# Layer-norm sums over pairs of blocks in a two-layer diffusion backbone on eight cores: GpSimd adds, shorter lag, reordered VectorE

## The chip, the cores and the metric

The kernel runs on the 8 cores of one Trainium2 chip, as one program with other data on each core. The time is the device time of the slowest core in microseconds. Each core has TensorE (matmuls into PSUM), VectorE, ScalarE, GpSimd and SyncE with queues of their own; they wait for each other through semaphores.

## The reference, cut to what matters

Two layers, each of which ends its two halves in a layer norm over 1024 channels (`x = LN(alpha * x + gate1 * y)` behind the mixers, `x = LN(alpha * x + gate2 * ConvFFN(...))` behind the FFN):

```python
def _layer_norm(x, g, b):
    xf = x.astype(jnp.float32)
    mu = jnp.mean(xf, axis=-1, keepdims=True)
    var = jnp.mean(jnp.square(xf - mu), axis=-1, keepdims=True)
    y = (xf - mu) * lax.rsqrt(var + LN_EPS)
    return (y * g.astype(jnp.float32) + b.astype(jnp.float32)).astype(x.dtype)
```

Each core holds 1024 tokens of 1024 channels. The mixers are attention, a recurrent unit and a convolution module, merged and multiplied by `w_out`; the FFN has an up-projection to 2 x 2816 channels, a depthwise convolution, a gate and a down-projection.

## The kernel before, in words

**Layout.** x lies transposed in SBUF, `xT[128, 8, 1024]` in fp32: 8 blocks n of 128 channels on the partitions, the tokens in the columns. Work goes by halves of tokens th = 0, 1 (512 columns) and blocks n; `idx = th * 8 + n` counts the 16 pieces. Each engine has one program written out by hand, and its order is fixed: an engine that waits holds everything behind it. An event is a semaphore and a value; `grp` counts groups of matmuls, `by_dve` and `by_act` what VectorE and ScalarE have read from PSUM.

**The four stages that the change touches** are a projection with the layer norm behind it: tag "1" (`pe_out`, kind "out", 8 matmuls of 512 columns a piece) and tag "2" (`pe_dn`, kind "dn", 22 matmuls a piece), in each of the two layers. For piece idx:
- TensorE: the group of the projection; then, LN_LAG pieces later, `pe_sums`: a matmul of `onesb` with the bf16 copy of x (`cv2`) and one with its square (`sq2`), which add up the 8 blocks of a half in two PSUM banks. `cv2` and `sq2` have three buffers.
- VectorE, `dve_residual`: x += gate * projection from PSUM (the residual).
- ScalarE, `act_squares`: Square into `sq2` and Copy into `cv2`.
- When the 8 blocks of half 0 are summed, in the middle of half 1: `act_mean` (mean squared, mean), `dve_var`, `act_rstd` (Ln, then Exp of -0.5 times it: 1/std), and for each block c `dve_centre` (x -= mean), `dve_scale` (x *= 1/std), `act_h` (scale and shift to bf16, hT, the input of the next matmuls). `Z_AT[tag][n]` says how many blocks of half 0 are treated behind piece n of half 1. Half 1 follows behind the loop, with three centrings ahead.

The residual of piece 8 + n stands in VectorE's queue ahead of that piece's centrings and scalings, and behind those of the piece before.

**Around them.** In tag "2" of layer 0, `pe_dn` puts four groups of modulation matmuls (`pe_mod(l + 1, idx)`, 32 matmuls of one column) behind pieces 0 to 3; pieces 0 to 2 are computed but for their last two of 22 matmuls before the loop, so that their last matmuls follow each other closely. In layer 1 the first half of the result is transposed (`pe_yt`, 8 matmuls a tile of 128 tokens, two tiles behind piece 14 and two behind 15, all through banks 4 and 5) and copied out of PSUM by ScalarE (`act_yt`) and VectorE (`dve_yt`), then stored by SyncE's queue.

**Weights** stream through four slots. GpSimd issues the loads: `pool_use(name)` issues all tiles up to three behind `name`, and each first waits for the last matmul of the tile four before it in the list. Beside that GpSimd multiplies the FFN's gate (`gTc`) and builds taps. In the stages of the change it had only loads to issue.

Of the kernel before, what the change touches and what calls it, by code (L numbers as in the profile page):

```python
# [203 lines left out]
def build_program():  # L204
# [9 lines left out]
    def sb(name, shape, dt):  # L214
        return es.enter_context(nc.sbuf_tensor("sb_" + name, list(shape), dt))
# [47 lines left out]
    esink = sb("esink", [128, DEPTH, 8], F32)  # L263
    fin = sb("fin", [128, 32], F32)
    fint = sb("fint", [32, 128], F32)
    fcwf = sb("fcwf", [128, DEPTH, 2, 2, NFF], F32)
    attnT = sb("attnT", [128, 4, T], BF16)
    lruT = sb("lruT", [128, 4, T], BF16)
# [37 lines left out]
    def tsl(th):  # L306
        return slice(th * 512, (th + 1) * 512)
# [99 lines left out]
    def sig(name, step=1):  # L407
        sigs.append(Sig(es.enter_context(nc.semaphore(name)), step))
        return sigs[-1]
# [48 lines left out]
    cvo_ok = sig("cvo_ok")  # L458
    ln_act = sig("ln_act")
    ln_dve = sig("ln_dve")  # L460
    dnw_in = sig("dnw_in", 16)
    conf_ok = sig("conf_ok")
    m1_ok = sig("m1_ok")
# [16 lines left out]
    def PG(group):  # L480
        return psum[:, banks.of[group], :]
# [23 lines left out]
    BY_HALF = [(n, th) for th in range(2) for n in WIN_CHUNKS[:10]]  # L505
    IN_ORDER = (BY_TILE, BY_HALF)
    GATES = ((0, 0), (0, 1), (1, 1), (1, 0))
    LN_LAG = 3
    Z_AT = {"1": (0, 0, 0, 2, 1, 2, 1, 2), "2": (0, 0, 0, 2, 3, 3, 0, 0)}
    YT_AT = {14: (0, 1), 15: (2, 3)}  # L510


# [279 lines left out]
    def pe_sums(pe, l, tag, th, n):  # L792
        idx = th * 8 + n
        if n == 0:
            for q in range(2):
                pe_bank(pe, ("ln", l, tag, th, q), 4 + 2 * th + q)
        pe.wait_ge(consts, "ones")
        pe.wait_ge(ln_act, (l, tag, "copy", idx))
        pe.matmul(PG(("ln", l, tag, th, 0)), onesb[:, :], cv2[:, idx % 3, :], start=(n == 0), stop=(n == 7))
        pe.matmul(PG(("ln", l, tag, th, 1)), onesb[:, :], sq2[:, idx % 3, :], start=(n == 0),  # L800
                  stop=(n == 7)).then_inc(ln_sum, (l, tag, idx))

    def pe_out(pe, l):
        for idx in range(16 + LN_LAG):
# [106 lines left out]
    def act_squares(act, l, tag, kind, th, n):  # L911
        idx = th * 8 + n
        act.wait_ge(by_dve, (kind, l, n, th))
        if idx >= 3:
            act.wait_ge(ln_sum, (l, tag, idx - 3))
        act.activation(sq2[:, idx % 3, :], xT[:, n, tsl(th)], AF.Square).then_inc(ln_act, (l, tag, "sq", idx))
        act.activation(cv2[:, idx % 3, :], xT[:, n, tsl(th)], AF.Copy).then_inc(ln_act, (l, tag, "copy", idx))

    def act_mean(act, l, tag, th):
        ps = PG(("ln", l, tag, th, 0))  # L920
# [27 lines left out]
        act.activation(YT[tb][:, 0:512], PG(("yt", tb, 0)), AF.Copy).then_inc(by_act, ("yt", tb, 0))  # L948

    def act_proj_ln(act, l, tag, kind):  # L950
        for n in range(8):
            act_squares(act, l, tag, kind, 0, n)
        c = 0
        for n in range(8):
            act_squares(act, l, tag, kind, 1, n)
            if n + 8 == LN_LAG + 7:
                act_mean(act, l, tag, 0)
            if n + 8 == LN_LAG + 8:
                act_rstd(act, l, tag, 0)
            for k in range(Z_AT[tag][n]):  # L960
                act_h(act, l, tag, 0, c)
                c += 1
            if tag == "2" and l + 1 == DEPTH:
                for tb in YT_AT.get(n + 8, ()):
                    act_yt(act, tb)
        act_mean(act, l, tag, 1)
        act_rstd(act, l, tag, 1)
        for c in range(8):
            act_h(act, l, tag, 1, c)
# [489 lines left out]

    def dve_centre(dve, l, tag, th, c):  # L1460
        z = xT[:, c, tsl(th)]
        dve.wait_ge(ln_act, (l, tag, "copy", th * 8 + c))
        dve.wait_ge(by_act, ("ln", l, tag, th, 0))
        dve.tensor_tensor(z, z, mean2[:, th, :], ALU.subtract).then_inc(ln_dve, (l, tag, "sub", th, c))

# [10 lines left out]
    def dve_proj_ln(dve, l, kind, gcol, tag):  # L1476
        for n in range(8):
            dve_residual(dve, l, kind, gcol, n, 0)
            if tag == "2" and l + 1 < DEPTH and n == 4:
                dve_mod_a(dve, l + 1)  # L1480
        c = 0
        for n in range(8):
            dve_residual(dve, l, kind, gcol, n, 1)
            if n + 8 == LN_LAG + 7:
                dve_var(dve, l, tag, 0)
            for k in range(Z_AT[tag][n]):
                dve_centre(dve, l, tag, 0, c)
                dve_scale(dve, l, tag, 0, c)
                c += 1
            if tag == "2" and l + 1 == DEPTH:  # L1490
                for tb in YT_AT.get(n + 8, ()):
                    dve_yt(dve, tb)
        dve_var(dve, l, tag, 1)
        for c in range(3):
            dve_centre(dve, l, tag, 1, c)
        for c in range(8):
            dve_scale(dve, l, tag, 1, c)
            if c + 3 < 8:
                dve_centre(dve, l, tag, 1, c + 3)
# [70 lines left out]
    def pool_lru(pool, l):  # L1570
# [8 lines left out]
        pool_use(pool, ("fa", l, 2))  # L1579
        pool_use(pool, ("fa", l, 3))  # L1580

    def pool_program(pool):
        pool.tile = 0
        pool_weights(pool, NSLOT - 1)
# [8 lines left out]
        for l in range(DEPTH):  # L1593
            if l > 0:
                pool.wait_ge(grp, ("fin", l - 1))
            pool.dma_start(lruw[:], lruw_d[l]).then_inc(ld["lruw"], l)
            if l == 0:
                pool_use(pool, ("mod", 0, 3))
                pool.wait_ge(h_dve, (0, 0, 7, 1))
                pool.wait_ge(h_ok, (0, 0, H_ACT - 1, 1))  # L1600
            else:
                pool.wait_ge(h_ok, (l, 0, 7, 1))
            for e_ in range(2):
                pool.memset(cvaug[:, e_::2, :, 64 - 64 * e_:128 - 64 * e_], 1.0).then_inc(ones_ok, (l, "ctx", e_))
            for e_ in range(2):
                pool.memset(vaug[:, e_::2, :, 64 - 64 * e_:128 - 64 * e_], 1.0).then_inc(ones_ok, (l, "band", e_))
            pool.memset(xbpad[:, :, 0, 0:2], 0.0).then_inc(pads, (l, "xb", 0))
            pool.memset(xbpad[:, :, 3, SEG + 2:SEG + 3], 0.0).then_inc(pads, (l, "xb", 1))
            for i in range(2):
                pool.memset(urows[i][:, 0, 0:15], 0.0).then_inc(pads, (l, "u", 2 * i))  # L1610
                pool.memset(urows[i][:, 3, SEG + 15:SEG + 30], 0.0).then_inc(pads, (l, "u", 2 * i + 1))
            pool.memset(u4f[:, :, NSEG * UPP - 3:NSEG * UPP], 0.0).then_inc(pads, (l, "u4", 0))
            for i in range(16):
                ins = pool.tensor_scalar(lrudg[:, i, :], identb[:], V(l, "lcw", i, 1), ALU.mult)
            ins.then_inc(lrudg_ok, l)
            for g in range(2):
                for e_ in range(2):
                    pool.dma_start(cvaug[:, g * 2 + e_, :, e_ * 64:(e_ + 1) * 64],
                                   cv_d[l][:, g * 64:(g + 1) * 64].rearrange("(k p) n -> p k n", p=128)).then_inc(cv_in, l)
            for j in range(3):  # L1620
                pool_use(pool, ("win", l, j))
            pool_use(pool, ("mod", l, 4))
            for th in range(2):
                pool.wait_ge(by_act, ("tok", l, "v", th))
                for g in range(2):
                    for e_ in range(2):
                        ins = pool.tensor_copy(vaug[:, g * 2 + e_, th * 4:(th + 1) * 4, e_ * 64:(e_ + 1) * 64],
                                               vtok[:, th * 4:(th + 1) * 4, g * 64:(g + 1) * 64])
                ins.then_inc(vaug_ok, (l, th))
            for j in range(5, 12):  # L1630
                pool_use(pool, ("mod", l, j))
            pool_lru(pool, l)
            for n in range(8):
                pool_use(pool, ("mb", l, n))
            for j in range(2):
                pool_use(pool, ("out", l, j))
            for c in range(NFF):
                if c % 2 == 0:
                    pool_use(pool, ("up", l, c // 2))
                if c % 4 == 2 and c < 16:  # L1640
                    pool.wait_ge(by_dve, ("P", l, 15, 2))
                    pool.dma_start(dnw[:, c // 4, :, :], weight_source("dn", l, c // 4, NFF, 128, DN_OFF[(l, c // 4)])).then_inc(dnw_in, (l, c // 4))
                pool.wait_ge(gelu_ok, (l, c))
                pool.wait_ge(by_dve, ("up", l, c, 1))
                pool.tensor_tensor(gTc(c), vt[:, c % 2, :], gl[:, c % 2, :], ALU.mult).then_inc(gate_ok, (l, c))
            if l + 1 < DEPTH:
                for j in range(4):
                    pool_use(pool, ("mod", l + 1, j))
            for n in range(4, 8):
                pool_use(pool, ("dn", l, n))  # L1650


    def sp_program(sp):
# [284 lines left out]
```

## Time and profile before

| what | value |
|---|---|
| median of 3 runs | 1325.98 us (1325.54 to 1326.12) |
| the profiled execution | 1325.0 us, span of its slowest core 1323.3 us |
| spans of the 8 cores | 1317.1 to 1323.3 us |
| TensorE busy | 1166.5 us (88%) |
| VectorE, ScalarE, GpSimd busy | 823.7 us (62%), 699.0 us (53%), 210.6 us (16%) |
| chain that ended last | TensorE 72%, VectorE 11%, issue 6%, DMA 5%, ScalarE 5% |
| projection and layer norm, tag "1" | 384 to 440 us and 1005 to 1062 us |
| projection and layer norm, tag "2" | 599 to 690 us and 1222 to 1313 us |

The span runs from the first to the last instruction of the slowest core; the execution's time is 1.7 us more. Busy time is a sum over the execution; the chain is the work that ended last, followed back from the end, and tells what sets the time. A busy TensorE is not one at its peak, and idle time of an engine that nobody waits for costs nothing.

### The profile page before, as it was taken

What the parts mean: (1) busy time and instruction counts of PE and PEld (TensorE: products, weight loads), DVE (VectorE), ACT (ScalarE), POOL (GpSimd) and SP (SyncE); (2) the same over time, 40 slices, a digit from 0 to 9 for tenths busy, and PEclk for the clock granted to TensorE, in tenths of its full rate; (3) what the DMA queues carried; (4) which work ended last, traced back from release to release, by engine and by line L of the source; (5) the groups of instructions that cost most, each with busy time, mean ns of one, the idle gap of its engine ahead of it and who ended that gap; (6) DMA issues with size and microseconds to landing.
All of it is one profiled execution on the core that took longest, in us unless ns stands there. A gap on an engine that the chain in (4) does not pass through costs nothing.

```text
span 1323.3 us, 18896 instructions; the slowest of 8 cores (1317.1 to 1323.3 us)
## 1 busy us (share of the span) xinstructions
PE 1166.5 (88%) x6469; PEld 534.9 (40%) x6578; DVE 823.7 (62%) x1155; ACT 699.0 (53%) x842; POOL 210.6 (16%) x239
## 2 busy tenths in 40 slices
PE   3398869989997999999997987998999799999994
PEld 3243324434443344444443343443444234444443
DVE  2284866757645888871279675765754778876144
ACT  2127857756236665442363785784524666553254
POOL 1411010100000133340014101100000023333000
PEclk9598979989998999999999998999999889999997
DMA  9999933460973066667068991445195325643003
GB/s 213 157 137 231 146 55 62 101 124 1 182 169 64 7 112 107 99 84 120 0 112 106 240 157 36 89 87 108 24 207 121 64 35 105 114 80 66 0 1 127
DMA packets 66892, 134.00 MB, mean 101 GB/s; under 512 B 11568, under 2 KB 46960, under 8 KB 62960
## 3 DMA queue, kind: packets, MB, share of 16 engines
q0 software_dynamic: 45328, 94.51, 45.4%
q1 hardware_dynamic: 21472, 38.28, 10.0%
q8 instruction: 55, 0.90, 0.3%
q14 instruction: 37, 0.30, 0.1%
HBM read 203.22 MB, written 14.71 MB: 165 GB/s over the span
## 4 chain that ended last, share of the span: by engine, by line
PE 72%; DVE 11%; issue 6%; DMA 5%; ACT 5%; DVEq 0%; ACTq 0%; POOLq 0%
PE ps L135 71%; DVE sb_xT L144 4%; ACT sb_arena L141 3%; DMA sb_wsl<-w_in_ext 3%; DVE sb_arena L144 2%; DMA sb_wsl<-w_mod 1%; ACT L141 1%; DVE sb_arena L156 1%; DVE sb_arena L162 1%; DVE sb_xT L150 1%; DMA sb_wsl<-wts 1%; DVE sb_arena L150 1%; PE ps L138 1%; DVE sb_arena L159 1%; DVE sb_arena L147 0%
## 5 line engine op out<-in xcount | busy, mean ns | idle before, releaser
L135 PE MATMUL ps<-sb_hT,sb_wsl 128*128 128x512 bf16 x2690 | 620.2, 385 | 29.7 <-DMA sb_wsl<-w_in_ext 9.7
L135 PEld LDWEIGHTS ps<-sb_hT,sb_wsl 128*128 128x128 bf16 x2752 | 271.4, 99 | 366.5 <-issue 55.8
L150 DVE SCALAR_TENSOR_TENSOR sb_arena<-ps,sb_vecs,sb_arena 128x1020 f32<-128x1020 f32 x176 | 220.2, 1273 | 50.4 <-ACT sb_arena L141 50.1
L141 ACT ACTIVATE sb_arena<-ps,sb_vecs 128x1024 f32<-128x1024 f32 x104 | 123.5, 1189 | 160.6 <-PE ps L135 77.1
L141 ACT ACTIVATE sb_arena<-sb_xT 128x512 bf16<-128x512 f32 x128 | 73.3, 621 | 131.4 <-DVE sb_xT L150 113.6
L135 PE MATMUL ps<-sb_arena 128*128 128x512 bf16 (+7 forms) x591 | 115.6, 339 | 17.9 <-DVE sb_arena L156 12.2
L141 ACT ACTIVATE sb_arena<-ps,sb_hbm 128x512 f32<-128x512 f32 x96 | 65.6, 688 | 117.5 <-PE ps L135 111.6
L150 DVE SCALAR_TENSOR_TENSOR sb_xT<-ps,sb_der,sb_xT 128x512 f32<-128x512 f32 x64 | 47.8, 749 | 127.7 <-PE ps L135 122.7
L168 POOL DMA_DIRECT2D sb_wsl<-wts x63 | 35.1, 557 | 512.9 <-PE ps L135 512.7
L144 DVE TENSOR_TENSOR sb_xT<-sb_xT,sb_arena 128x512 f32<-128x512 f32 x160 | 103.7, 686 | 20.7 <-ACT sb_arena L141 14.1
L141 ACT ACTIVATE sb_arena<-ps 128x512 f32<-128x512 f32 (+4 forms) x140 | 87.3, 643 | 46.7 <-PE ps L135 37.8
L141 ACT ACTIVATE sb_arena<-sb_arena 128x1024 bf16<-128x1024 f32 (+2 forms) x88 | 84.5, 972 | 9.8 <-DVE sb_xT L150 4.5
L150 DVE SCALAR_TENSOR_TENSOR sb_arena<-sb_arena,ps 128x512 f32<-128x512 f32 x64 | 43.8, 685 | 68.5 <-PE ps L135 68.5
L141 ACT ACTIVATE sb_arena<-ps,sb_ctxb 128x1024 bf16<-128x1024 f32 x64 | 71.3, 1114 | 23.4 <-PE ps L135 22.9
L135 PE MATMUL ps<-sb_arena,sb_onesb 128*128 128x512 bf16 x157 | 49.0, 407 | 24.4 <-ACT sb_arena L141 15.3
L135 PEld LDWEIGHTS ps<-sb_arena 128*128 128x128 bf16 (+1 forms) x608 | 37.7, 95 | 80.8 <-issue 74.1
L135 PE MATMUL ps<-sb_arena,sb_wsl 128*128 128x512 bf16 x282 | 67.7, 379 | 0.0
L144 DVE TENSOR_TENSOR sb_arena<-sb_arena 128x1024 f32<-128x1024 f32 (+2 forms) x60 | 58.0, 975 | 14.6 <-ACT sb_arena L141 12.4
L162 DVE RECIPROCAL sb_arena<-sb_arena 128x512 f32<-128x512 f32 x16 | 53.7, 3353 | 0.5
L135 PE MATMUL ps<-sb_lruT,sb_wsl 128*128 128x512 bf16 x189 | 49.4, 384 | 3.5 <-DMA sb_wsl<-wts 1.9
L135 PE MATMUL ps<-sb_confT,sb_wsl 128*128 128x512 bf16 x186 | 48.5, 384 | 4.5 <-ACT sb_confT L141 4.2
L147 DVE TENSOR_SCALAR sb_arena<-ps,sb_esink 64x512 f32<-64x512 f32 x32 | 24.0, 750 | 45.3 <-PE ps L135 44.4
(113 smaller groups left out, 1239.1 us busy)
## 6 DMA issues: line engine op xcount, KB each, us to landing
sb_wsl<-wts POOLq DMA_DIRECT2D x30, 1024.0 KB, 9.7
sb_wsl<-w_mod POOLq DMA_DIRECT2D x24, 1024.0 KB, 19.3
sb_wsl<-wts POOLq DMA_DIRECT2D x24, 768.0 KB, 11.1
sb_upad<-sb_confT SPq DMA_DIRECT2D x128, 71.3 KB, 2.4
xk<-sb_xT SPq DMA_DIRECT2D x16, 512.0 KB, 19.8
sb_xT<-xk SPq DMA_DIRECT2D x16, 512.0 KB, 13.0
sb_arena<-wts POOLq DMA_DIRECT2D x8, 704.0 KB, 13.0
sb_wsl<-wts POOLq DMA_DIRECT2D x8, 704.0 KB, 7.9
```

Of the source, the lines that this page charges most:

```text
L135: return Ins(self.e and self.e.matmul(out, lhsT, rhs, start=start, stop=stop))
L138: return Ins(self.e and self.e.transpose(out=out, in_=in_, identity=identity))
L141: return Ins(self.e and self.e.activation(out=out, in_=in_, func=func, **kw))
L144: return Ins(self.e and self.e.tensor_tensor(out=out, in0=in0, in1=in1, op=op))
L147: return Ins(self.e and self.e.tensor_scalar(out=out, in0=in0, scalar1=scalar1, scalar2=scalar2, op0=op0, op1=op1))
L150: return Ins(self.e and self.e.scalar_tensor_tensor(out=out, in0=in0, scalar=scalar, in1=in1, op0=op0, op1=op1))
L156: return Ins(self.e and self.e.tensor_copy(out=out, in_=in_))
L159: return Ins(self.e and self.e.stream_shuffle(out=out, in_=in_, mask=mask))
L162: return Ins(self.e and self.e.reciprocal(out=out, in_=in_))
L168: return Ins(self.e and self.e.dma_start(out=out, in_=in_))
```

## The change

The layer norms of x are summed otherwise, in all four stages:
- Copies: ScalarE's 16 copies of a stage are gone. GpSimd adds two neighbouring blocks of fp32 x into a bf16 `cv2` (`pool_pair`, 8 per stage), and TensorE sums these (4 per half instead of 8). Squares stay as they were, one per block, and now come first.
- Lag: sums are issued two pieces behind instead of three. What is tied to the lag (mean, var and 1/std of half 0) moves one piece ahead, and the mean goes in front of that piece's square.
- Order on VectorE: `Z_AT` spreads half 0's blocks from one piece earlier on; two centrings (`CEN`) go behind var at once, and behind each scaling goes the centring of the block after next.
- Table: a Ln of one column (`lnwarm`) at the head of `act_proj_ln`, ahead of the squares.
- GpSimd's queue: in tag "1" the adds stand around the load of `("out", l, 1)`; in tag "2" they stand behind the loads up to `("dn", l, 4)`, with those of dn 5 to 7 between the adds of half 1.

```diff
@@ -505,8 +508,9 @@
     BY_HALF = [(n, th) for th in range(2) for n in WIN_CHUNKS[:10]]
     IN_ORDER = (BY_TILE, BY_HALF)
     GATES = ((0, 0), (0, 1), (1, 1), (1, 0))
-    LN_LAG = 3
-    Z_AT = {"1": (0, 0, 0, 2, 1, 2, 1, 2), "2": (0, 0, 0, 2, 3, 3, 0, 0)}
+    LN_LAG = 2
+    Z_AT = {"1": (0, 0, 1, 1, 2, 1, 2, 1), "2": (0, 0, 2, 3, 3, 0, 0, 0)}
+    CEN = 2
     YT_AT = {14: (0, 1), 15: (2, 3)}
 
 
@@ -795,10 +799,12 @@
             for q in range(2):
                 pe_bank(pe, ("ln", l, tag, th, q), 4 + 2 * th + q)
         pe.wait_ge(consts, "ones")
-        pe.wait_ge(ln_act, (l, tag, "copy", idx))
-        pe.matmul(PG(("ln", l, tag, th, 0)), onesb[:, :], cv2[:, idx % 3, :], start=(n == 0), stop=(n == 7))
-        pe.matmul(PG(("ln", l, tag, th, 1)), onesb[:, :], sq2[:, idx % 3, :], start=(n == 0),
-                  stop=(n == 7)).then_inc(ln_sum, (l, tag, idx))
+        pe.wait_ge(ln_act, (l, tag, "sq", idx))
+        ins = pe.matmul(PG(("ln", l, tag, th, 1)), onesb[:, :], sq2[:, idx % 3, :], start=(n == 0), stop=(n == 7))
+        if n % 2 == 1:
+            pe.wait_ge(ln_pool, (l, tag, "pair", idx // 2))
+            ins = pe.matmul(PG(("ln", l, tag, th, 0)), onesb[:, :], cv2[:, (idx // 2) % 3, :], start=(n == 1), stop=(n == 7))
+        ins.then_inc(ln_sum, (l, tag, idx))
 
     def pe_out(pe, l):
         for idx in range(16 + LN_LAG):
@@ -914,7 +920,6 @@
         if idx >= 3:
             act.wait_ge(ln_sum, (l, tag, idx - 3))
         act.activation(sq2[:, idx % 3, :], xT[:, n, tsl(th)], AF.Square).then_inc(ln_act, (l, tag, "sq", idx))
-        act.activation(cv2[:, idx % 3, :], xT[:, n, tsl(th)], AF.Copy).then_inc(ln_act, (l, tag, "copy", idx))
 
     def act_mean(act, l, tag, th):
         ps = PG(("ln", l, tag, th, 0))
@@ -948,14 +953,16 @@
         act.activation(YT[tb][:, 0:512], PG(("yt", tb, 0)), AF.Copy).then_inc(by_act, ("yt", tb, 0))
 
     def act_proj_ln(act, l, tag, kind):
+        act.wait_ge(consts, "ones")
+        act.activation(lnwarm[:, :], onesb[:, 0:1], AF.Ln).then_inc(warm, (l, tag))
         for n in range(8):
             act_squares(act, l, tag, kind, 0, n)
         c = 0
         for n in range(8):
+            if n + 8 == LN_LAG + 7:
+                act_mean(act, l, tag, 0)
             act_squares(act, l, tag, kind, 1, n)
             if n + 8 == LN_LAG + 7:
-                act_mean(act, l, tag, 0)
-            if n + 8 == LN_LAG + 8:
                 act_rstd(act, l, tag, 0)
             for k in range(Z_AT[tag][n]):
                 act_h(act, l, tag, 0, c)
@@ -1459,7 +1466,6 @@
 
     def dve_centre(dve, l, tag, th, c):
         z = xT[:, c, tsl(th)]
-        dve.wait_ge(ln_act, (l, tag, "copy", th * 8 + c))
         dve.wait_ge(by_act, ("ln", l, tag, th, 0))
         dve.tensor_tensor(z, z, mean2[:, th, :], ALU.subtract).then_inc(ln_dve, (l, tag, "sub", th, c))
 
@@ -1483,9 +1489,12 @@
             dve_residual(dve, l, kind, gcol, n, 1)
             if n + 8 == LN_LAG + 7:
                 dve_var(dve, l, tag, 0)
+                for k in range(CEN):
+                    dve_centre(dve, l, tag, 0, k)
             for k in range(Z_AT[tag][n]):
-                dve_centre(dve, l, tag, 0, c)
                 dve_scale(dve, l, tag, 0, c)
+                if c + CEN < 8:
+                    dve_centre(dve, l, tag, 0, c + CEN)
                 c += 1
             if tag == "2" and l + 1 == DEPTH:
                 for tb in YT_AT.get(n + 8, ()):
@@ -1578,6 +1587,24 @@
         pool_taps(pool, l, 3)
         pool_use(pool, ("fa", l, 2))
         pool_use(pool, ("fa", l, 3))
+
+    def pool_pair(pool, l, tag, kind, th, p):
+        i = th * 4 + p
+        pool.wait_ge(by_dve, (kind, l, 2 * p + 1, th))
+        if i >= 3:
+            pool.wait_ge(ln_sum, (l, tag, 2 * (i - 3) + 1))
+        pool.tensor_tensor(cv2[:, i % 3, :], xT[:, 2 * p, tsl(th)], xT[:, 2 * p + 1, tsl(th)], ALU.add).then_inc(ln_pool, (l, tag, "pair", i))
+
+    def pool_proj_ln(pool, l, tag, kind, use):
+        for p in range(4):
+            pool_pair(pool, l, tag, kind, 0, p)
+        for p in range(2):
+            pool_pair(pool, l, tag, kind, 1, p)
+        for name in use[:-1]:
+            pool_use(pool, name)
+        pool_pair(pool, l, tag, kind, 1, 2)
+        pool_use(pool, use[-1])
+        pool_pair(pool, l, tag, kind, 1, 3)
 
     def pool_program(pool):
         pool.tile = 0
@@ -1632,8 +1659,8 @@
             pool_lru(pool, l)
             for n in range(8):
                 pool_use(pool, ("mb", l, n))
-            for j in range(2):
-                pool_use(pool, ("out", l, j))
+            pool_use(pool, ("out", l, 0))
+            pool_proj_ln(pool, l, "1", "out", (("out", l, 1),))
             for c in range(NFF):
                 if c % 2 == 0:
                     pool_use(pool, ("up", l, c // 2))
@@ -1646,8 +1673,8 @@
             if l + 1 < DEPTH:
                 for j in range(4):
                     pool_use(pool, ("mod", l + 1, j))
-            for n in range(4, 8):
-                pool_use(pool, ("dn", l, n))
+            pool_use(pool, ("dn", l, 4))
+            pool_proj_ln(pool, l, "2", "dn", (("dn", l, 5), ("dn", l, 6), ("dn", l, 7)))
 
 
     def sp_program(sp):
```

## Rows read from the trace of the kernel before

**Rows 1.** The profile's page, its chain that ended last, by engine.

```profile
PE 72%; DVE 11%; issue 6%; DMA 5%; ACT 5%; DVEq 0%; ACTq 0%; POOLq 0%
```

**Rows 2.** The chain in order of time: start us, us, what.

```profile
439.14 0.82 ACT sb_hT L141
```

**Rows 3.** Stretch's length; busy PE, PEld, DVE, ACT, POOL; granted clock; DMA share; GB/s.

```profile
416.70:427.40 10.70, 3.47 (x9) 0.70 (x10) 10.07 (x17) 9.08 (x14) 0.53 (x1) 0.64 0.53 99
```

**Rows 4.** Timeline, layer 0, tag "1": start, us, engine, instruction, count, idle before.

```profile
383.72 6.85 PE L135 MATMUL ps<-sb_arena,sb_wsl 128*128 128x512 bf16 x31
...
385.73 0.75 DVE L150 SCALAR_TENSOR_TENSOR sb_xT<-ps,sb_der,sb_xT 128x512 f32<-128x512 f32 x1
386.57 1.15 ACT L141 ACTIVATE sb_arena<-sb_xT 128x512 bf16<-128x512 f32 x2 [2.77 <-DVE sb_xT L150]
...
410.05 0.59 PE L135 MATMUL ps<-sb_arena,sb_onesb 128*128 128x512 bf16 x2
...
411.97 1.28 ACT L141 ACT_TABLE_LOAD   x1
...
413.26 1.35 ACT L141 ACTIVATE sb_arena<-sb_arena 128x512 f32<-128x512 f32 x2
...
424.36 0.74 DVE L150 SCALAR_TENSOR_TENSOR sb_xT<-ps,sb_der,sb_xT 128x512 f32<-128x512 f32 x1
...
427.35 8.75 PE L135 MATMUL ps<-sb_hT,sb_wsl 128*128 128x512 bf16 x33
...
428.72 1.06 ACT L141 ACTIVATE sb_arena<-ps 128x512 f32<-128x512 f32 x2
...
430.54 9.71 DVE L144 TENSOR_TENSOR sb_xT<-sb_xT,sb_arena 128x512 f32<-128x512 f32 x16
430.72 1.35 ACT L141 ACTIVATE sb_arena<-sb_arena 128x512 f32<-128x512 f32 x2 [0.94 <-DVE sb_arena L147]
```

**Rows 5.** Timeline, layer 0, end of the attention, GpSimd and VectorE.

```profile
173.75 1.91 POOL L144 TENSOR_TENSOR sb_arena<-sb_stk,sb_vecs 128x1024 bf16<-128x1024 f32 x1 [1.64 <-PE ps L135]
173.88 2.33 DVE L144 TENSOR_TENSOR sb_attnT<-sb_arena 128x512 bf16<-128x512 f32 x1 [0.17 <-DVE sb_arena L162]
...
175.62 2.35 POOL L144 TENSOR_TENSOR sb_confT<-sb_stk,sb_vecs 128x1024 bf16<-128x1024 f32 x1
```

**Rows 6.** Groups of VectorE instructions, shapes apart.

```profile
L144 DVE TENSOR_TENSOR sb_xT<-sb_xT,sb_arena 128x512 f32<-128x512 f32 x160 | 103.7, 686 | 20.7 <-ACT sb_arena L141 14.1 <-DVE sb_arena L150 0.5
```

**Rows 7.** Timeline, one step of the FFN.

```profile
580.48 1.05 ACT L141 ACTIVATE sb_arena<-sb_arena 128x1024 bf16<-128x1024 f32 x1
581.73 2.13 POOL L144 TENSOR_TENSOR sb_upad<-sb_arena 128x1024 bf16<-128x1024 f32 x1 [4.77 <-ACT sb_arena L141]
...
582.90 1.27 DVE L150 SCALAR_TENSOR_TENSOR sb_arena<-ps,sb_vecs,sb_arena 128x1020 f32<-128x1020 f32 x1
```

**Rows 8.** Timeline, layer 0, tag "2".

```profile
608.90 0.53 POOL L168 DMA_DIRECT2D sb_wsl<-wts  x1 [5.02 <-PE ps L135]
...
610.74 1.86 PE L135 MATMUL ps<-sb_lruT,sb_wsl 128*128 128x512 bf16 x4 [1.93 <-DMA sb_wsl<-wts]
...
675.32 1.15 ACT L141 ACTIVATE sb_arena<-sb_xT 128x512 bf16<-128x512 f32 x2 [2.98 <-PE ps L135]
...
676.62 0.59 PE L135 MATMUL ps<-sb_arena,sb_onesb 128*128 128x512 bf16 x2 [1.00 <-ACT sb_arena L141]
...
677.30 1.08 ACT L141 ACTIVATE sb_arena<-ps 128x512 f32<-128x512 f32 x2 [0.83 <-PE ps L135]
```

**Rows 9.** Timeline, layer 1, tag "2".

```profile
1222.02 1.46 PE L135 MATMUL ps<-sb_arena 128*128 128x512 bf16 x6
...
1285.05 0.59 PE L135 MATMUL ps<-sb_arena,sb_onesb 128*128 128x512 bf16 x2
...
1287.61 1.06 PE L138 MATMUL ps<-sb_ident,sb_xT 128*128 128x128 f32 x8 [1.97 <-ACT sb_xT L141]
...
1290.30 0.81 PE L135 MATMUL ps<-sb_lruT,sb_wsl 128*128 128x512 bf16 x3
```

More of the change, by code:

```diff
@@ L265, in build_program @@
     fint = sb("fint", [32, 128], F32)
+    lnwarm = sb("lnwarm", [128, 1], F32)
     fcwf = sb("fcwf", [128, DEPTH, 2, 2, NFF], F32)
@@ L460, in build_program @@
     ln_dve = sig("ln_dve")
+    ln_pool = sig("ln_pool")
+    warm = sig("warm")
     dnw_in = sig("dnw_in", 16)
```

## The prediction

> **What bounds the kernel now.** I read the page's chain first: TensorE carries 72% of it, VectorE 11% [rows 1]. So one long TensorE stream is broken at a few places. The chain in order of time puts four of these where the change works, the layer norms behind the output projection (tag "1", near 416 to 440 and 1038 to 1062 us) and behind the FFN's down-projection (tag "2", near 674 and 1285 to 1313); in the first, VectorE's work and a last h at 439.14 stand between two TensorE stretches [rows 2]. Of that one I asked for the windows: up to 416.7 TensorE is full; then it is busy 3.47 of 10.7 us at a granted clock of 0.64, while VectorE (10.07) and ScalarE (9.08) are full [rows 3]. The timeline says why. Take t0 = 383.72, the projection's first matmul. 122 matmuls stand between t0 and the pair of sums at 410.05, so one costs m = 26.33/122 = 0.2158 us; the last of 16 groups ends, by the code's order, at t0 + 152m = 416.5 [rows 4]. Yet its residual runs at 424.36 and the mean of the half at 428.72, t0 + 45.0, because VectorE got the first half's 1/std only at 414.6 and then alternates with ScalarE's squares, copies and h [rows 4]. From there 11.25 us run to the end of the last h at 439.97, paced by 16 multiplications and subtractions in a row (9.71 us) [rows 2, 4].
>
> **Tag "1", worked out from t0.** Names: E_k is the end of output group k, R_k its residual, which starts 0.28 behind E_k (385.73 against t0 + 8m) and lasts 0.75 [rows 4]; I take 0.67 to the next instruction when others follow, as ends overlap.
> - Removed: 16 copies on ScalarE, each half of a 1.15 us pair [rows 4], and 8 of 32 sum matmuls. By the code's order E_k becomes m(8(k+1) + (k−2) + floor((k−2)/2)): E9 = 19.4, E11 = 23.5, E13 = 27.6, E14 = 29.8, E15 = 31.7 instead of 32.8. The sums of block 7 end at 92m = 19.9; they ended at 104m = 22.4.
> - The mean starts 0.25 behind the last sum (677.30 against 676.62 + 2m) [rows 8], at 20.1; from mean to VectorE's first centring pass 1.82 us and to the end of Exp 3.35 (428.72, 430.54, 430.72 + 1.35) [rows 4]. So centring starts at 22.0 and 1/std is there at 23.5. It was at 413.26 + 1.35 − t0 = 30.9, with 1.28 of table load in front [rows 4]. The early load falls into ScalarE's idle 2.77 us before the first square [rows 4]; uncovered it would cost 1.3 there, and that square has two whole groups before its sum.
> - GpSimd's add. The trace has none of f32 and f32 in 512 columns. Nearest: its product of 1024 columns took 2.13 us [rows 7]; half is 1.07, which I take; the ends are 1.07 and, if the time does not shrink with the columns, 2.13. It starts 0.2 behind its releaser (581.73 against 580.48 + 1.05) [rows 7], and TensorE follows 0.15 behind what it waits for (676.62 against 675.32 + 1.15) [rows 8]. In the first half of tokens pair p is due two groups after R_(2p+1): 19m + m − 1.03 − 0.35 = 2.9 us of room, so nothing waits.
> - The lock. At 173.75 GpSimd multiplied for 1.91 us; the VectorE multiplication that started at 173.88, both inputs in SBUF, took 2.33 [rows 5] against a mean of 686 ns for 512 columns of f32 [rows 6]: it stood until GpSimd was done. The next GpSimd product, started while VectorE worked, took 2.35 instead of 1.91, so it stood 0.44 [rows 5]. A VectorE instruction that reads PSUM and one SBUF tensor ran its 1.27 us inside a GpSimd product [rows 7]. So an add stops centrings and scalings, not residuals. In the second half three of four adds meet them. By 0.61 us each (9.71/16): centres 0, 1 to 23.2; R10 to 23.9; scale 0, centre 2 to 25.1; R11 to 25.8; scale 1 to 26.4, add to 27.5, centre 3 to 28.1; R12 to 28.8; four to 31.2; R13 to 31.9; scale 4 to 32.5, add to 33.6, centre 6 to 34.2; R14 to 34.9; three to 36.7; R15 to 37.45; scale 7 to 38.05, add to 39.1. The sum matmul at 39.25 at the low clock ends at 39.7, the mean starts at 39.95 instead of 45.0. Gain 5.05 us; the 11.25 behind it stay. Block 11's pair is ready at 27.65 against E13 = 27.6: no wait to speak of.
> - Bounds: with a free lock VectorE finishes R15 at 35.25 and the mean starts at 37.3, gain 7.7. If pair (1,0)'s add stops VectorE too (1.07) and a meeting costs another 0.44: gain 5.05 − 1.5 = 3.5. The clock was at 0.64 on average in the gap, below its upper level of 2.4 GHz [rows 3]; TensorE still idles 5 to 8 us there, so I keep its slow restart. If it stayed up, 1.6 us more per stage: 33 matmuls from 427.35 took 8.75 where 33m are 7.1 [rows 4].
> The Trainium skill, "SBUF — State Buffer", § Who interferes with whom, says that a VectorE instruction with two SBUF inputs and a GpSimd instruction that reads SBUF exclude each other for a whole instruction; the trace agrees, with the 2.33 us. By "GPSIMD Engine Reference", § 3, a two-input add of 2048 fp32 columns takes 4497 ns, which as an estimate is 1.12 us for 512; with it each tag "1" stage would gain 4.9.
>
> **Queues.** In tag "1" the load of up tile 2 now stands behind pair (1,1) and that of tile 3 behind (1,3): issue some 3 and 6 us later. They are read two and three tiles (13.8 us each, 64 × m) into the FFN: hidden. In tag "2" of layer 0 the adds stand behind the load of ("dn",7), issued at 608.90 when ("mod",3) ends; the add of pair 0 can only follow at 609.6 to 610.7. TensorE's sums of block 1 stand ahead of ("dn",4), which waits for its own load until 610.74 anyway [rows 8]. Left: one to two matmuls and a wake, 0.3 us.
>
> **Tag "2".** Groups of 22 matmuls (4.75 us) leave VectorE time; the table load was hidden already. Layer 0: five sum matmuls fewer ahead of the last group's end, 1.1 us; behind it the sums ran from 676.62 for 2m, and the mean comes 0.25 earlier (one matmul behind the add instead of two behind the copy) [rows 8]. Less the 0.3: gain 1.0. Layer 1: the first three groups end 2m apart, from 1222.45 to 1223.32 [rows 9], so with a lag of two block 0's sum is asked for at 1223.3, while its residual ends at 1222.45 + 1.03 = 1223.5 and its square at 1224.2: a new wait of 0.9. Four sum matmuls fewer give it back. In step 14 TensorE waited 1.97 us for the first half's h before transposing; from the end of group 14 at 1285.05 to group 15 at 1290.30 pass 5.25 us [rows 9]. The h are now two steps ahead; left are the square in front of ScalarE's copy (until 1.7), the copy (2.25), the second tile's transposes: 3.45. Gain 1.8. In step 15 one copy fewer stands in front of ScalarE's output copy (0.6) and of six sum matmuls behind the transposes three are gone (0.6): 1.1, since one moves ahead. Together 2.8.
>
> **Sum.** 2 × 5.05 + 1.0 + 2.8 = 13.9 us. The profiled execution took 1325.0 us with a span of 1323.3; it would take 1311.1. The three runs' median is 1.0 above it: 1325.98 − 13.9 = 1312.1.
>
> **The rivals.**
> - *Free lock* (1306.8): GpSimd's adds slip between VectorE's instructions. 2 × 7.7 + 3.8 = 19.2. For it: the second product stood only 0.44. Against: 173.88. 18%.
> - *Dear adds* (1318): the add takes 2.13, or every add stops VectorE for a wait and an add. In tag "1" two adds stop VectorE and a third stands before the mean: each further us costs 3; 1.07 more costs 3.2 per stage, about 1 in each tag "2". 13.9 − 8.4 = 5.5 up to 10.8 us of gain, 1320.5 to 1315. 20%.
> - *Little moves* (within 0.2%): in tag "1" the second half's start stays where it is, as VectorE loses to adds what it wins by the earlier 1/std; in tag "2" only the sum matmuls (1.1 + 0.9) less the new waits (1.2) remain: 0.8, 1325.2. 5%. That the warm-up doesn't move the load belongs here: 1.3 us per tag "1" stage lost alone, or with Ln and Exp in two loads 1.28 on each step, some 10 us. Against it: one load served Ln, Exp and the squares behind them [rows 4].
> - *Slower*: an add over 3 us. It holds VectorE twice and the mean once in each tag "1" stage and passes its 2.9 us of room, so 1.07 + 13.9/8 = 2.8 us is where the gain is used up, and at 3.2 the kernel is 0.2% slower; at 4 us, 1335. Nothing in the rows of 2.13 for double the columns speaks for it. 5%.
> My forecast has the rest, 52%.
>
> **How the numbers follow.** The likeliest is 1312. The range takes in the free lock at its foot and the dear adds up to 1319.5: 1305 to 1319.5; outside are the last two and the ends of the others, below 2 in 10. The likeliest one's own is 1309 to 1315 (the clock, 0.3 us at each wake). 0.2% is 2.65 us, about what a measurement of this kernel can tell from no change. Faster: 0.52 + 0.18 + 0.20 = 0.90; same 0.05; slower 0.05.
>
> **What the changed profile would show.** GpSimd adds of 128x512, mean near 1.1 us; a table load before the first square; 1/std of the first half 7 us earlier against the projection's start; centrings or scalings of over 1.2 us beside pairs (1,1) and (1,2); the mean of the second half 40 us behind t0; TensorE's 1.97 us wait at the first transposes gone; a wait of 0.9 in front of the first sum of layer 1's tag "2". It would be wrong if the adds take over 2 us, if TensorE waits for GpSimd within the projection, or if residuals too are held by adds.

## The result and the profile after

Against the kernel before on the same chips the change gives 0.9891 of the time (95% interval 0.9871 to 0.9910), 14.5 us of 1326, so 1311.5 us; timed again beside two variants, 0.9907 (0.9848 to 0.9966). The prediction was 1312. In many executions one half of the chip ran at a lower clock, with every kernel; ratios leave these executions out, and the intervals below are read on cores that ran at the usual clock.

The clearest reading is a table of intervals, each from a row of the timeline to another, on all 8 cores. A stage goes from its first residual to its last mean (for layer 0's tag "1" before: 385.73 to 428.72 [rows 4]); "to next" is from there to the next stage's first residual. Means over the cores in us, of the execution before and of a profile of the changed kernel:

| stretch | before | changed | difference | forecast |
|---|---|---|---|---|
| start to tag "1", layer 0 | 384.06 | 384.22 | +0.2 | 0 |
| tag "1", layer 0 | 42.98 | 37.22 | −5.76 | −5.05 |
| to next | 171.67 | 170.42 | −1.24 | 0 |
| tag "2", layer 0 | 75.51 | 76.64 | +1.14 | −1.0 |
| to next | 330.94 | 330.64 | −0.3 | 0 |
| tag "1", layer 1 | 42.86 | 37.23 | −5.63 | −5.05 |
| to next | 171.63 | 171.69 | +0.1 | 0 |
| tag "2", layer 1 | 78.02 | 74.80 | −3.22 | −2.8 |
| to the end | 23.09 | 22.75 | −0.3 | 0 |
| whole | 1320.76 | 1305.61 | −15.15 | −13.9 |

The stretches are not independent of each other. Behind the first stage, cores 1 and 3 of the changed kernel have 171.7 us and the others 170.0, but in the stretch behind tag "2" of layer 0 these two have 328.7 and the others 331.3. So between the end of layer 0's tag "1" and the start of layer 1's, all three stretches together, the change saves 0.4 us on the mean (578.1 before, 577.7 after), where 1.0 was forecast.

The page's chain, where VectorE's share stayed (compare [rows 1]); below it GpSimd's adds in the groups of instructions:

```profile
PE 74%; DVE 11%; issue 6%; DMA 4%; ACT 4%; POOL 0%; DVEq 0%; ACTq 0%; POOLq 0%
```

```profile
L144 POOL TENSOR_TENSOR sb_arena<-sb_xT 128x512 bf16<-128x512 f32 x32 | 43.8, 1369 | 162.2 <-DVE sb_xT L150 153.8 <-PE ps L135 8.4
```

The timeline of the changed kernel, layer 0, tag "1", core 3 (columns as in [rows 4]); t0, the first matmul of the projection, is 388.82 − 0.28 − 8m = 386.8:

```profile
386.91 1.28 ACT L141 ACT_TABLE_LOAD   x1
...
388.82 0.75 DVE L150 SCALAR_TENSOR_TENSOR sb_xT<-ps,sb_der,sb_xT 128x512 f32<-128x512 f32 x1
389.67 0.63 ACT L141 ACTIVATE sb_arena<-sb_xT 128x512 bf16<-128x512 f32 x1 [1.26 <-DVE sb_xT L150]
...
391.45 1.27 POOL L144 TENSOR_TENSOR sb_arena<-sb_xT 128x512 bf16<-128x512 f32 x1 [3.39 <-DVE sb_xT L150]
...
409.11 1.35 ACT L141 ACTIVATE sb_arena<-sb_arena 128x512 f32<-128x512 f32 x2 [0.58 <-DVE sb_arena L147]
...
412.95 2.13 POOL L144 TENSOR_TENSOR sb_arena<-sb_xT 128x512 bf16<-128x512 f32 x1 [4.21 <-PE ps L135]
...
414.53 2.90 DVE L144 TENSOR_TENSOR sb_xT<-sb_xT,sb_arena 128x512 f32<-128x512 f32 x4
...
415.22 0.38 PE L135 MATMUL ps<-sb_arena,sb_onesb 128*128 128x512 bf16 x1 [0.41 <-POOL sb_arena L144]
...
418.02 2.35 DVE L144 TENSOR_TENSOR sb_xT<-sb_xT,sb_arena 128x512 f32<-128x512 f32 x2
...
418.30 1.52 POOL L144 TENSOR_TENSOR sb_arena<-sb_xT 128x512 bf16<-128x512 f32 x1 [3.22 <-DVE sb_xT L150]
...
422.76 0.74 DVE L150 SCALAR_TENSOR_TENSOR sb_xT<-ps,sb_der,sb_xT 128x512 f32<-128x512 f32 x1
...
423.71 1.51 POOL L144 TENSOR_TENSOR sb_arena<-sb_xT 128x512 bf16<-128x512 f32 x1 [3.38 <-DVE sb_xT L150]
...
425.36 0.59 PE L135 MATMUL ps<-sb_arena,sb_onesb 128*128 128x512 bf16 x1 [0.36 <-POOL sb_arena L144]
...
426.05 1.08 ACT L141 ACTIVATE sb_arena<-ps 128x512 f32<-128x512 f32 x2 [1.04 <-PE ps L135]
```

Read down: the table load lies ahead of the first square; 1/std is there at 410.46, t0 + 23.7 (forecast 23.5; before 30.9). A free add takes 1.27 us. In the second half the first add of concern, that of pair (1,1), takes 2.13, as it stands while VectorE works, and TensorE waits 0.41 for it. Four VectorE instructions beside it take 2.90 where 0.61 each and an end make 2.5. Beside the add of pair (1,2), two take 2.35 instead of 1.28, so they stood 1.07. The last residual starts at t0 + 36.0 (forecast 36.7), the mean at t0 + 39.2 (forecast 39.95).

The granted clock (windows; columns as in [rows 3]). In the gap it is as low as before, on core 3 here. The interesting stretch is the next, TensorE at work again in the FFN; ahead of each row stands whose it is: before, core 4; changed, core 3; changed, core 0.

```profile
440.10:450.00 9.90, 9.61 (x36) 3.85 (x38) 6.45 (x10) 6.71 (x7) 0.00 (x0) 0.83 0.00 1
```

```profile
420.50:425.90 5.40, 1.50 (x4) 0.41 (x4) 3.60 (x6) 3.43 (x5) 2.03 (x2) 0.67 0.69 127
...
439.00:449.00 10.00, 10.00 (x40) 4.14 (x39) 7.79 (x12) 6.38 (x6) 0.00 (x0) 0.83 0.00 0
```

```profile
431.20:441.00 9.80, 9.70 (x45) 4.47 (x47) 7.66 (x12) 7.16 (x6) 0.30 (x1) 1.00 0.00 0
```

On core 0 the clock stays up where it was at 0.83, and the stretch behind the stage has 170.0 us instead of the 171.7 of core 3. The same change thus has two lengths behind its first stage, 1.7 us apart.

Layer 0, tag "2", core 3, answering to [rows 8]:

```profile
607.18 0.53 POOL L168 DMA_DIRECT2D sb_wsl<-wts  x1 [5.23 <-DVE sb_xT L150]
607.72 2.49 POOL L144 TENSOR_TENSOR sb_arena<-sb_xT 128x512 bf16<-128x512 f32 x2
609.14 0.38 PE L135 MATMUL ps<-sb_arena,sb_onesb 128*128 128x512 bf16 x1 [2.27 <-POOL sb_arena L144]
609.37 1.26 PE L135 MATMUL ps<-sb_lruT,sb_wsl 128*128 128x512 bf16 x4
610.42 1.91 PE L135 MATMUL ps<-sb_confT,sb_wsl 128*128 128x512 bf16 x4
```

TensorE waits 2.27 us for pair 0's add, which stood behind a load; the four matmuls behind it take 1.26 instead of 1.03 and the next four 1.91. The granted clock tells why (columns as in [rows 3]): changed, core 3, and then the same part of the stage before, core 1, where TensorE had waited 1.27 us for its load.

```profile
609.00:614.00 5.00, 4.86 (x15) 1.91 (x16) 0.00 (x0) 0.00 (x0) 1.21 (x1) 0.66 1.04 214
```

```profile
610.00:615.00 5.00, 5.00 (x25) 2.29 (x24) 0.83 (x2) 0.00 (x0) 0.00 (x0) 1.00 1.01 162
```

Layer 1, tag "2", core 0, answering to [rows 9]:

```profile
1206.79 0.38 PE L135 MATMUL ps<-sb_arena,sb_onesb 128*128 128x512 bf16 x1 [0.86 <-ACT sb_arena L141]
...
1267.65 0.38 PE L135 MATMUL ps<-sb_arena,sb_onesb 128*128 128x512 bf16 x1
1267.87 1.04 PE L138 MATMUL ps<-sb_ident,sb_xT 128*128 128x128 f32 x8
...
1270.08 1.07 PE L138 MATMUL ps<-sb_ident,sb_xT 128*128 128x128 f32 x8 [1.18 <-ACT sb_arena L141]
...
1270.98 1.03 PE L135 MATMUL ps<-sb_lruT,sb_wsl 128*128 128x512 bf16 x4
```

The new wait for block 0's square is 0.86 (forecast 0.9); the 1.97 us wait for h is gone; from the end of group 14 to group 15 pass 3.33 us (forecast 3.45, before 5.25).

### The profile page after: what moved, and what is told of

The parts are those of the page before. It is cut to its first block, busy times and chain, and to the rows that moved or that the text cites. A ratio compares the mean times of both kernels' runs of the same rounds, so it can differ in the third digit from the quotient of the medians.

```text
span 1390.0 us, 18884 instructions; the slowest of 8 cores (1303.8 to 1390.0 us)
## 1 busy us (share of the span) xinstructions
PE 1246.9 (90%) x6438; PEld 552.9 (40%) x6546; DVE 824.7 (59%) x1155; ACT 668.5 (48%) x782; POOL 254.9 (18%) x271
## 4 chain that ended last, share of the span: by engine, by line
PE 78%; DVE 8%; issue 5%; DMA 4%; ACT 3%; POOL 0%; DVEq 0%; ACTq 0%; POOLq 0%
PE ps L135 77%; DMA sb_wsl<-w_in_ext 3%; DVE sb_xT L144 3%; ACT sb_arena L141 2%; DVE sb_arena L144 1%; DMA sb_wsl<-w_mod 1%; DVE sb_arena L156 1%; DVE sb_arena L162 1%; PE ps L138 1%; ACT L141 1%; DVE sb_arena L159 1%; DVE sb_xT L150 1%; POOL sb_arena L144 0%; ACT sb_hT L141 0%; DVE sb_arena L147 0%
## 5 line engine op out<-in xcount | busy, mean ns | idle before, releaser
L135 PE MATMUL ps<-sb_hT,sb_wsl 128*128 128x512 bf16 x2691 | 680.6, 413 | 27.8 <-DMA sb_wsl<-w_in_ext 10.8
L135 PEld LDWEIGHTS ps<-sb_hT,sb_wsl 128*128 128x128 bf16 x2752 | 285.7, 104 | 409.0 <-issue 253.7
L135 PE MATMUL ps<-sb_arena 128*128 128x512 bf16 (+7 forms) x590 | 120.4, 356 | 16.5 <-DVE sb_arena L156 11.6
L141 ACT ACTIVATE sb_arena<-sb_xT 128x512 bf16<-128x512 f32 x64 | 40.3, 630 | 148.5 <-DVE sb_xT L150 140.2
L135 PE MATMUL ps<-sb_arena,sb_wsl 128*128 128x512 bf16 x284 | 75.2, 405 | 0.4
L144 POOL TENSOR_TENSOR sb_arena<-sb_xT 128x512 bf16<-128x512 f32 x32 | 43.7, 1368 | 164.8 <-DVE sb_xT L150 160.5
L135 PEld LDWEIGHTS ps<-sb_arena 128*128 128x128 bf16 (+1 forms) x608 | 37.4, 96 | 83.7 <-issue 77.5
L135 PE MATMUL ps<-sb_arena,sb_onesb 128*128 128x512 bf16 x121 | 42.4, 421 | 20.0 <-ACT sb_arena L141 7.7
```

Source lines behind the costliest of these rows:

```text
L135: return Ins(self.e and self.e.matmul(out, lhsT, rhs, start=start, stop=stop))
L141: return Ins(self.e and self.e.activation(out=out, in_=in_, func=func, **kw))
L144: return Ins(self.e and self.e.tensor_tensor(out=out, in0=in0, in1=in1, op=op))
```

## The experiments

**1. Add first.** Moves one add of layer 0's tag "2" ahead of a load.

```diff
+            pool_pair(pool, l, "2", "dn", 0, 0)
             pool_use(pool, ("dn", l, 4))
-            pool_proj_ln(pool, l, "2", "dn", (("dn", l, 5), ...))
+            pool_proj_ln(pool, l, "2", "dn", (("dn", l, 5), ...), 1)   # from pair 1
```

> Only change against the changed kernel: in tag "2" of layer 0 GpSimd adds the first pair before it waits to load ("dn",7). Theory (queue order): TensorE's 2.27 us wait for the add behind group 3 and the slow clock behind it go; from that stage's first residual to its last mean 74 to 75.5 us instead of 76.7, or about 0.3 us above the DMA's own wait for ("dn",4); the whole some 2 us below the changed kernel. Rival (the load of ("dn",4) is late anyway): the interval stays within 0.5 us of 76.7 and the wait is put down to the DMA. Tag "1" stays at 37.2 us in both.

Measured: 74.43 us on the mean (72.8 to 76.2), ratio 0.9869 (0.9848 to 0.9891) to the kernel before, lower than the changed kernel's 0.9891, but the two intervals overlap. Core 1 of the same kernel in its second run (that of experiment 8):

```profile
597.72 1.28 POOL L144 TENSOR_TENSOR sb_arena<-sb_xT 128x512 bf16<-128x512 f32 x1
...
602.26 0.59 PE L135 MATMUL ps<-sb_arena,sb_onesb 128*128 128x512 bf16 x2
602.94 0.57 POOL L168 DMA_DIRECT2D sb_wsl<-wts  x1 [3.95 <-DVE sb_xT L150]
...
603.80 1.02 PE L135 MATMUL ps<-sb_lruT,sb_wsl 128*128 128x512 bf16 x4 [0.95 <-DMA sb_wsl<-wts]
```

The add is done 3.3 us before its sum; what is left is the load's own wait. The first matmul of ("dn",4) starts, behind the stage's first residual, at 9.49 to 11.07 us on the 8 cores before (mean 10.21), at 11.64 to 11.80 in the changed kernel (11.76), and at 9.37 to 11.46 with the add first (10.34). So 1.4 of the 2.2 us are the earlier start; and behind the wait the granted clock, which fell on all 8 cores of the changed kernel, stays up on five of the 8. The queue theory holds.

**2. No early table load.** The Ln at the head of `act_proj_ln` is left out.

```diff
-        act.wait_ge(consts, "ones")
-        act.activation(lnwarm[:, :], onesb[:, 0:1], AF.Ln).then_inc(warm, (l, tag))
```

> Only change against the changed kernel: no early Ln, so the table load stands before the first half's Ln again. Theory: 1/std of half 0 is 1.28 us later in tag "1"; VectorE starts scaling that much later, and as it has no gap until the last residual, the last mean comes about 1.3 us later: first residual to last mean 38.5 instead of 37.2. Rival: scaling catches up in TensorE's pace, 37.2 to 37.5. Tag "2": no change in either.

Measured: tag "1" 38.34, so 1.12 us more; tag "2" 76.87 and 74.80. The theory holds, a little below its size. The mean span is 4.2 us longer than the changed kernel's (1309.83), more than the 2.2 of the two stages: the stretch behind layer 0's tag "1" also grew, to 171.52, and the one behind its tag "2" to 331.51.

**3. Copies instead of adds.** `act_squares` copies each block, `pe_sums` sums each, as before; GpSimd only loads.

```diff
+        act.activation(cv2[:, idx % 3, :], xT[:, n, tsl(th)], AF.Copy).then_inc(ln_act, (l, tag, "copy", idx))
...
-        pool_pair(pool, l, tag, kind, 1, 2)
-        pool_use(pool, use[-1])
-        pool_pair(pool, l, tag, kind, 1, 3)
```

> Only change against the changed kernel: ScalarE copies each block again and TensorE sums 8 blocks a half; lag two, VectorE's order and the early table load stay. Theory (adds win by fewer matmuls and a free ScalarE, and lose some by the lock): no instruction of VectorE is held; in tag "1" the last group ends 1.1 us later, the last mean within 1 us of the 37.2 of the changed kernel; tag "2" of layer 0 without the wait for GpSimd, 75 to 76; layer 1's tag "2" 1.5 to 2.5 us longer than 74.8. Rival (the adds carry the gain): tag "1" back to 41 or more.

Measured: tag "1" 36.02 (36.17 on the mean in layer 0), tag "2" 75.34 and 77.86. Its whole time against before is unclear, 1.0003 (0.9903 to 1.0103): in its profile four cores reach the first stage 20 us later than the other four, whose spans are 1307.0 on the mean. In tag "1" the adds cost 1.2 us against copies, a little more than the 1 that was expected, and the rival is out: the gain there does not come from the adds. In layer 1's tag "2" they are worth 3.06, more than the expected 1.5 to 2.5. There 8 matmuls make 1.7; TensorE's two waits for ScalarE's output copies are 1.48 each instead of 1.18 and 0.96 (0.8 together); and the first sum, which also waits for a copy, waits 1.39 instead of 0.86.

**4. Adds twice.** On the add-first kernel, each add of half 1 runs twice into the same tile.

```diff
+        if th == 1:
+            pool.tensor_tensor(cv2[:, i % 3, :], xT[:, 2 * p, tsl(th)], xT[:, 2 * p + 1, tsl(th)], ALU.add).then_inc(twice, (l, tag, i))
+            pool.wait_ge(twice, (l, tag, i))
```

> Against the add-first kernel of this call: each add of half 1 runs twice. Theory (an add holds VectorE's two-input instructions): in tag "1" two or three doubled adds hold VectorE and one more stands before the last mean, first residual to last mean 37.2 + 3 x 1.3 = 41 us. Rival (adds slip between): only the add before the mean counts, 38.5 us. In tag "2" layer 0 and 1 only the last add counts, up to 1.3 us each, in both.

Measured: 41.20 us in tag "1", 3.97 more for 1.27 each; 75.1 in layer 1's tag "2", 0.3 more; 75.7 in layer 0's, 1.2 more on the mean, with cores of the two kernels from 72.8 to 78.0. Core 6, around the doubled adds of pairs (1,0) and (1,1):

```profile
400.39 2.69 POOL L144 TENSOR_TENSOR sb_arena<-sb_xT 128x512 bf16<-128x512 f32 x2 [2.83 <-DVE sb_xT L150]
...
401.87 2.36 DVE L144 TENSOR_TENSOR sb_xT<-sb_xT,sb_arena 128x512 f32<-128x512 f32 x2
...
406.96 3.20 POOL L144 TENSOR_TENSOR sb_arena<-sb_xT 128x512 bf16<-128x512 f32 x2 [3.88 <-DVE sb_xT L150]
407.28 1.75 DVE L144 TENSOR_TENSOR sb_xT<-sb_xT,sb_arena 128x512 f32<-128x512 f32 x1
...
410.31 0.38 PE L135 MATMUL ps<-sb_arena,sb_onesb 128*128 128x512 bf16 x1 [2.22 <-POOL sb_arena L144]
```

One VectorE instruction takes 1.75 us instead of 0.69, and the first two centrings 2.36 instead of 1.28. The lock's price stands, and so does the factor of three for an add that grows by 1.27 us, but not by the pairs that the prediction named: counted from t0, pair (1,0), which held nothing in the changed kernel, costs 1.1, pair (1,1) 1.0, pair (1,2) 0.4, and the last add before the mean the remaining 1.4. The free lock is out, as it allowed 38.5.

**5. No centring ahead.** `CEN` and the two centrings behind var go; each scaling follows its own centring.

```diff
+                dve_centre(dve, l, tag, 0, c)
                 dve_scale(dve, l, tag, 0, c)
-                if c + CEN < 8:
-                    dve_centre(dve, l, tag, 0, c + CEN)
```

> Only change against the changed kernel: each scaling stands right behind its own block's centring again, none is done ahead (the spread of blocks over pieces stays). Theory: a scaling that waits for the instruction before it costs 0.7 instead of 0.6 us, and the first centring no longer falls before 1/std; some 1.2 to 2 us on the first-residual-to-last-mean interval of tag "1" (37.2 to 38.5 or 39). Rival: VectorE has that room, 37.2 to 37.5.

Measured: tag "1" 39.03, so 1.8 us more; tag "2" as in the changed kernel. The 1/std is there at t0 + 23.7 as in the changed kernel, so what the centrings ahead save is VectorE's time behind it, and VectorE has no room there.

**6. The early table load alone**, on the kernel before (the two lines of experiment 2 put in).

> Only change against the kernel before: the early Ln. Theory: in tag "1" scaling starts 1.3 us earlier and the last mean comes 1 to 1.3 us earlier, 41.7 to 42.0 instead of 42.99. Rival (the gain comes from the lag and the spread, which alone let VectorE use the time): under 0.3 us. Tag "2" stays in both.

Measured: tag "1" 41.56 and 41.45, 1.4 less, a little more than expected. A miss: layer 1's tag "2" has 76.32, 1.7 below the mean of before (1.2 below the 77.51 that five of its 8 cores have). There TensorE waited 1.97 us for h [rows 9], and an earlier 1/std shortens that; so the load was not hidden on this path. In experiment 2 leaving it out costs nothing there; the wait was already gone.

**7. The lag alone**, on the kernel before.

```diff
-    LN_LAG = 3
+    LN_LAG = 2
```

> Only change against the kernel before: sums two pieces behind instead of three, with mean, variance and 1/std of half 0 one piece earlier; copies, spread and table load as before. Theory: 1/std 2 to 3 us earlier, of which the old spread, that starts behind the residual of piece 11, uses what it can: last mean at 39.5 to 41 instead of 42.99. Rival (only the spread helps): above 42.

Measured: tag "1" 41.09, 1.9 less; layer 1's tag "2" 77.87. Above the expected 39.5 to 41 by a hair. The 1/std is there at t0 + 29.0 instead of 30.9, also 1.9 earlier and not the expected 2 to 3; so the old spread uses all of it, and it is the lag that brings less by itself. If they add up, lag and load alone make 3.3 of 5.76 us; no run has just these two. In layer 1's tag "2" TensorE's wait for h falls from 1.97 to 0.60 us, but the first sum now waits 1.39 for a square and a copy, so that nothing is gained there.

**8. Mixed.** On the add-first kernel: in tag "1" adds only in half 0, ScalarE's copies in half 1; and block 0's sum in layer 1's tag "2" goes behind group 3. It ran twice, the second time beside the changed and the add-first kernel.

```diff
+        if th == 1 and tag == "1":
+            act.activation(cv2[:, idx % 3, :], xT[:, n, tsl(th)], AF.Copy).then_inc(ln_act, (l, tag, "copy", idx))
...
+            if l == DEPTH - 1 and idx == LN_LAG + 1:
+                pe_sums(pe, l, "2", 0, 0)
```

> Against the add-first kernel: in tag "1" GpSimd adds only in half 0 and ScalarE copies in half 1, where adds hold VectorE (the all-copies kernel had 36.0 against 37.2); and in layer 1's tag "2" the sum of block 0 waits until behind group 3. Theory (lock): tag "1" 35.5 to 36.0 us, nothing of VectorE held; layer 1's tag "2" 73.9 instead of 74.8. Rival (the all-copies gain came from elsewhere): tag "1" 37 or more. The whole 3 to 4 us below the add-first kernel, some 1.6% below the kernel before.

> The changed kernel itself beside the next two on one chip: 1.0 to 1.2% below the kernel before. Intervals as before: tag "1" 37.2, tag "2" 76.6 and 74.8 us.

> The add-first kernel on the same chip: theory (queue order) 0.5 to 3 us below the changed kernel, by what the load of ("dn",4) leaves of the wait; rival (load late anyway): no difference.

> The mixed kernel on the same chip: tag "1" 1.65 us shorter in each layer and layer 1's tag "2" 1.0 shorter than the add-first kernel: 4.3 us below it, 5 to 7 below the changed kernel, ratio to the kernel before about 0.985. Rival: the shorter intervals are given back by a slower clock behind them (171.2 instead of 170.0 us to the next stage), 1.5 to 3 us below the add-first kernel.

Measured, means over 8 cores in the second run (the first gave 35.6 and 73.8 us for tag "1" and layer 1's tag "2"):

| | tag "1", l. 0 | to next | tag "2", l. 0 | to next | tag "1", l. 1 | to next | tag "2", l. 1 | to end | mean span | ratio to before |
|---|---|---|---|---|---|---|---|---|---|---|
| changed | 37.22 | 170.42 | 76.64 | 330.64 | 37.23 | 171.69 | 74.80 | 22.75 | 1305.6 | 0.9907 (0.9848 to 0.9966) |
| add first | 37.23 | 170.21 | 74.45 | 331.16 | 37.23 | 171.69 | 74.80 | 22.72 | 1303.9 | 0.9870 (0.9851 to 0.9890) |
| mixed | 35.57 | 171.21 | 73.74 | 332.91 | 35.47 | 170.72 | 73.77 | 23.50 | 1301.6 | 0.9868 (0.9849 to 0.9888) |

The stages shrink as expected (1.7 and 1.0 us), in all 4.5 us; the mean span falls by 2.3 and the measured ratio not at all, where 4.3 us were expected. So the rival holds: part of it is given back behind the stages, 1.0 us behind the first one and 1.8 in the stretch behind layer 0's tag "2". The two cores 1, from 430 to 440 us, the mixed kernel first, then add first, and the mixed one's FFN matmuls:

```profile
430.00:440.00 10.00, 7.65 (x26) 2.89 (x27) 6.65 (x10) 6.29 (x8) 0.00 (x0) 0.83 0.01 2
```

```profile
430.00:440.00 10.00, 7.80 (x35) 3.15 (x34) 6.86 (x13) 7.07 (x8) 0.00 (x0) 1.00 0.10 20
```

```profile
433.36 8.82 PE L135 MATMUL ps<-sb_hT,sb_wsl 128*128 128x512 bf16 x32 [0.33 <-ACT sb_hT L141]
```

32 matmuls take 8.82 us where 32m are 6.9. In the attention of layer 1 its clock is granted lower too: 0.91 and 0.90 on core 1 from 700 to 760 and from 760 to 830 us, where add first has 0.94 and 0.93. Why it is granted lower there stays open.

## Why the prediction was right, and where it was wrong

**Tag "1"** (forecast 5.05 per stage, measured 5.76 and 5.63). The chain was right: 1/std comes at 23.7 (forecast 23.5), the lock takes part of it back, the last add stands before the mean. Of the 7.2 us by which 1/std is earlier, the lag alone is worth 1.9 and the table load alone 1.4 (experiments 7 and 6); the rest, the mean in front of the square and the missing copies by the prediction's account, was not run apart. Two terms were mis-sized. VectorE stood 1.5 us, not 2.1, since the add of pair (1,1) stood itself (2.13) and held VectorE for only 0.4; that is the 0.7 us by which the stage is shorter than forecast. And the add takes 1.27, not 1.07, which costs only about 0.1 before the mean, where it starts beside the last scaling and not behind it. One of the prediction's own signs of being wrong did appear, "if TensorE waits for GpSimd within the projection": 0.41 us for pair (1,1), where it said "no wait to speak of". In tag "1" this is without effect, since VectorE is the later one at the next residuals; in tag "2" of layer 0 it is the miss below. Experiments 2, 3 and 5 price the parts: 1.1 the table load, 1.8 the centring ahead, 1.2 the loss that the adds bring against copies. So in tag "1" the gain is that of the order and of the earlier 1/std, and the adds, from which the change has its name, are a cost. The Trainium skill, "SBUF — State Buffer", § Who interferes with whom, has an exclusive lock between a VectorE instruction with two SBUF inputs and a GpSimd instruction that reads SBUF. The two VectorE instructions that took 2.35 us instead of 1.28 and the one that took 1.75 instead of 0.69 agree.

**"So I keep its slow restart".** In the gap that was so. What was not foreseen is the stretch behind: 1.7 us less on the cores where the clock stays up at the start of the FFN, on the mean 1.24 in layer 0 and nothing in layer 1. It is no gain of the whole by itself, as the two cores without it (1 and 3) had 2.6 us less in the third stretch (328.7 and 331.3).

**Tag "2" of layer 0** (forecast −1.0, measured +1.14): the step that failed is "TensorE's sums of block 1 stand ahead of ("dn",4), which waits for its own load until 610.74 anyway", and with it the 0.3 us left over for the wait. The row was of core 4, where that load came latest of all, 1.93 us late; on the others it was 0.35 to 1.68. On core 4 the step holds: 77.63 before, 76.57 after, 1.06 less, and ("dn",4) begins 0.7 later. On the mean it begins 1.55 later, not 0.3. And the sum had no term for the clock: behind the longer wait it falls on all 8 cores of the changed kernel (0.66 in the row above). Before, it fell only on cores 0 and 4, which waited longest (77.38 and 77.63 us for the stage; the other six have 74.37 to 75.28). A cover is worth what it is on each core, and I had read one. Experiment 1 takes 2.2 us of it back.

**Tag "2" of layer 1** (forecast 2.8; 2.7 on core 4, 3.22 on the mean, as before some cores had 78.9 instead of 77.5). Its pieces came singly: 0.86 for 0.9 and 3.33 for 3.45. "The table load was hidden already" was wrong for this stage by experiment 6, without effect on the sum, since the lag and the new order removed the same wait: the lag alone leaves 0.60 of the 1.97 us (experiment 7).

**The whole.** −13.9 forecast, −14.5 by ratio, −15.15 by spans: the tag "1" stages gave 1.3, the stretch behind the first of them 1.2 and layer 1's tag "2" 0.4 more, layer 0's tag "2" gave 2.1 less. That the whole came within 1.3 us of the forecast is in part luck, since these misses cancel. The rivals: the free lock is excluded by experiment 4; dear adds would need 2.13 us a piece, where a free one takes 1.27; the slower case needs over 3; and with little moving the gain would have been 0.8 us.

## What to carry to other kernels

Ask of each operation moved to GpSimd which two-input VectorE instructions stand beside it, and count it there and again in front of whoever waits for it: here 1.27 us more in each add cost 3.97. In a queue written by hand, put work that somebody waits for ahead of a wait that nobody hurries. Check a cover on every core, since the wait for the same load differed by 1.6 us from core to core. And read the stretches behind a stage too before a gain of 1 or 2 us in it is called a gain of the whole.

## What the runs showed of the hardware that was not expected

- GpSimd's add of two fp32 tiles of 512 columns takes 1.27 us, 60% of its product of 1024 columns (2.13), not half; another such product took 1.91 [rows 5], with which it is 66%. 1.12, the estimate from the Trainium skill, "GPSIMD Engine Reference", § 3, is short of it too.
- The stretch behind a stage comes in lengths 0.9 to 2.5 us apart (before: 170.0, 170.9, 172.4; changed: 170.0 or 171.7), with the granted clock at the FFN's start. 4.5 us saved in the stages of the mixed kernel are 2.3 in the spans.
- Whether the granted clock falls behind a short wait is not told by the wait's length alone: in tag "2" of layer 0 of the add-first kernel, second run, it fell on core 0 behind a wait of 1.22 us (stage 75.80 us) and stayed up on core 5 behind one of 1.30 (74.19).
